# A two-layer attention encoder: latents' first transposes 6 to 7 features later, and a query weight ring of five raw slots with separate lower halves

### Which function is being tuned?

```python
h = rmsnorm(x, norm_g)
proj = h @ w_in
c_q, c_kv, k_r, gate = jnp.split(proj, [Q_RANK, Q_RANK + KV_RANK, Q_RANK + KV_RANK + MLA_ROPE], axis=-1)
q = (rmsnorm(c_q, q_norm_g) @ w_uq).reshape(B, S, MLA_HEADS, MLA_NOPE + MLA_ROPE)
kv = (rmsnorm(c_kv, kv_norm_g) @ w_ukv).reshape(B, S, MLA_HEADS, MLA_NOPE + MLA_V)
q_n = rmsnorm(q[..., :MLA_NOPE], qn_g)
q_r = rope(rmsnorm(q[..., MLA_NOPE:], qr_g), cos, sin)
# ... attention over all keys, then
o = o.reshape(B, S, MLA_WIDTH) * jax.nn.silu(gate)
x = x + o @ w_o          # then a sliding-window layer of the same build
```

### What was edited?

The transposes of tiles 0, 1 and 2 move from features (2, 6), (2, 13) and (3, 8) to (2, 13), (3, 3) and (3, 10), counted as (tile, feature). In Queries the raw blocks get 5 slots of their own, whose next load waits for VectorE's lo of the block 5 before (no longer for TensorE); hi and lo get 4 slots each, which TensorE's use frees; and blocks are rounded 3 steps ahead, not 4. The first x features are rounded in three groups between the weight blocks, not in four. Four small tensors are laid out in another order.

```diff
+        if self.lo_depth is not None:
+            sb(f"{self.name}_raw_place", [P, self.depth, size])
+        self.lo = sb(f"{self.name}_lo", [P, self.lo_depth or self.depth, size], F32R)
...
+    def lo_place(self, n):
+        return self.place_of(n) if self.lo_depth is None else n % self.lo_depth
...
         if n >= self.depth:
-            sp.wait_ge(self.used, n - self.depth + 1)
+            sp.wait_ge(self.used if self.lo_depth is None else self.lo_made, n - self.depth + 1)
...
-        if self.hi_depth < self.depth and n >= self.hi_depth:
+        if (self.hi_depth < self.depth or self.lo_depth is not None) and n >= self.hi_depth:
             act.wait_ge(self.used, n - self.hi_depth + 1)
...
         dve.wait_ge(self.hi_made, n + 1)
+        if self.lo_depth is not None and n >= self.lo_depth:
+            dve.wait_ge(self.used, n - self.lo_depth + 1)
...
-                TURNS = {(2, 6): 0, (2, 13): 1, **{(t, 8): t - 1 for t in range(3, NT)}}
+                TURNS = {(2, 13): 0, (3, 3): 1, (3, 10): 2, **{(t, 8): t - 1 for t in range(4, NT)}}
...
-        self.ws = WeightStream(nc, "query_w", keep["ring"], blocks, 6, early=2)
+        self.ws = WeightStream(nc, "query_w", keep["ring"], blocks, 5, early=2, hi_depth=4, lo_depth=4)
...
-        AHEAD = 4
+        AHEAD = 3
...
-        x_sum, c_sum, r_rows = sb("x_sum", [P, LIVE]), sb("c_sum", [P, LIVE]), sb("r_rows", [P, LIVE])
...
+        x_sum, c_sum, _, c_squares = (sb(n, s) for n, s in (("x_sum", [P, LIVE]), ("c_sum", [P, LIVE]), ("between", [P, ROPE]),
+                                                            ("c_squares", [P, SUB, LIVE])))
+        r_rows = sb("r_rows", [P, LIVE])
...
-        c_squares = sb("c_squares", [P, SUB, LIVE])
```

More of the change, by code:

```diff
@@ L74, with __init__ @@
 class WeightStream:
-    def __init__(self, nc, name, ring, blocks, depth, early=0, hi_depth=None, shift=0):
+    def __init__(self, nc, name, ring, blocks, depth, early=0, hi_depth=None, shift=0, lo_depth=None):
+        self.lo_depth = lo_depth
         self.shift = shift
@@ L86, in place @@
         size = self.raw.shape[-1]
-        self.lo = sb(f"{self.name}_lo", [P, self.depth, size], F32R)
+        if self.lo_depth is not None:
+            sb(f"{self.name}_raw_place", [P, self.depth, size])
+        self.lo = sb(f"{self.name}_lo", [P, self.lo_depth or self.depth, size], F32R)
         self.hi = sb(f"{self.name}_hi", [P, self.hi_depth, size], F32R)
@@ L120, in slot @@
         return (x[:, at, 0:self.size(n)] for x, at in ((self.raw, self.place_of(n)), (self.hi, n % self.hi_depth),
-                                                       (self.lo, self.place_of(n))))
+                                                       (self.lo, self.lo_place(n))))
     def round(self, act, n):
@@ L141, in part @@
         cols = self.blocks[n].shape[2]
-        return (x[:, at, k * cols + a:k * cols + b] for x, at in ((self.hi, n % self.hi_depth), (self.lo, self.place_of(n))))
+        return (x[:, at, k * cols + a:k * cols + b] for x, at in ((self.hi, n % self.hi_depth), (self.lo, self.lo_place(n))))
 def three_passes(nc, to, left, right, first, last, clear=None):
```

### What did one profiled run look like?

The page is one execution under the profiler, slowest core; times in us unless marked ns, Lnnn a source line. Parts: engine busy times, 40 slices in busy tenths (PEclk is TensorE's granted clock), DMA queues, the critical chain, the costliest instruction groups (busy, mean ns, idle before and its releaser), DMA issues. The chain is left out here.

```text
span 937.4 us, 14180 instructions; the slowest of 8 cores (922.3 to 937.4 us)
## 1 busy us (share of the span) xinstructions
PE 865.6 (92%) x5514; PEld 795.7 (85%) x5514; DVE 585.7 (62%) x873; ACT 527.4 (56%) x1099; POOL 161.9 (17%) x267
## 2 busy tenths in 40 slices
PE   4989959998999999999999999969999988889897
PEld 4989959998989899999989998959999866667675
DVE  3444349757785455455555545465777389999965
ACT  4665446565654555555555554544555466777744
POOL 0001013011202332333223232301221020000000
PEclk9899978999999999999999999998888999999989
DMA  8884246674660100001000000065696598889776
GB/s 220 256 259 157 83 155 193 187 213 122 194 192 34 46 23 23 24 24 45 24 23 23 24 24 24 6 219 148 197 290 202 164 300 238 262 271 296 239 209 217
DMA packets 41618, 137.06 MB, mean 146 GB/s; under 512 B 7888, under 2 KB 8336, under 8 KB 39760
## 3 DMA queue, kind: packets, MB, share of 16 engines
q1 hardware_dynamic: 41552, 136.16, 47.5%
HBM read 135.09 MB, written 1.05 MB: 145 GB/s over the span
## 5 line engine op out<-in xcount | busy, mean ns | idle before, releaser
L137 DVE TENSOR_TENSOR second_w_lo<-second_w_raw,second_w_hi 128x1024 fp32r<-128x1024 f32 x136 | 166.8, 1243 | 50.6 <-ACT second_w_hi L130 50.0
L130 ACT ACTIVATE second_w_hi<-second_w_raw 128x1024 fp32r<-128x1024 f32 x136 | 138.1, 1052 | 47.0 <-DMA second_w_raw<-in_second_blocks 23.8
L149 PE MATMUL la_kv<-kv_w_hi,c_hi 128*128 128x256 f32 x512 | 147.5, 288 | 0.5 <-DVE la_v_lo L1320 0.5
L150 PE MATMUL la_kv<-kv_w_lo,c_hi 128*128 128x256 f32 x512 | 144.6, 282 | 0.0
L151 PE MATMUL la_kv<-kv_w_hi,c_lo 128*128 128x256 f32 x512 | 144.6, 282 | 0.0
L159 PE MATMUL q_banks<-q_x_both,q_query_w_hi 128*128 128x384 f32 x320 | 102.2, 388 | 12.4 <-DVE q_x_both L824 6.3
L149 PEld LDWEIGHTS la_kv<-kv_w_hi,c_hi 128*128 128x128 f32 x512 | 97.4, 190 | 1.6 <-DVE la_v_lo L1320 0.7
L150 PEld LDWEIGHTS la_kv<-kv_w_lo,c_hi 128*128 128x128 f32 x512 | 97.7, 191 | 0.9
L151 PEld LDWEIGHTS la_kv<-kv_w_hi,c_lo 128*128 128x128 f32 x512 | 97.6, 191 | 0.0
L149 PE MATMUL kl_banks<-kl_latent_w_hi,kl_x_hi 128*128 128x288 f32 x256 | 79.3, 310 | 14.5 <-DVE kl_latent_w_lo L447 12.7
L159 PE MATMUL sl_banks<-qn,second_w_hi 128*128 128x384 f32 x256 | 81.5, 390 | 3.3 <-PEq L2006 3.3
(11 more groups left out here) (277 smaller groups left out, 2129.6 us busy)
## 6 DMA issues: line engine op xcount, KB each, us to landing
second_w_raw<-in_second_blocks SPq DMA_DIRECT2D x136, 512.0 KB, 6.3
ring<-in_gate_blocks SPq DMA_DIRECT2D x40, 512.0 KB, 4.4
ring<-in_x_rows SPq DMA_DIRECT2D x8, 1024.0 KB, 5.3
kv_w_raw<-in_ukv_blocks SPq DMA_DIRECT2D x16, 512.0 KB, 3.6
x_place<-in_x_tiles SPq DMA_DIRECT2D x6, 1024.0 KB, 6.6
ring<-in_uq_blocks SPq DMA_DIRECT2D x16, 384.0 KB, 3.3
kl_raw<-in_latent_blocks SPq DMA_DIRECT2D x8, 576.0 KB, 13.9
x_place<-in_x_tiles SPq DMA_DIRECT2D x8, 256.0 KB, 13.6
```

Source lines behind the costliest of these rows:

```text
L130: self.nc.scalar.activation(hi, raw, ACT.Copy).then_inc(self.hi_made, 1)
L137: self.nc.vector.tensor_tensor(lo, raw, hi.bitcast(F32), ALU.subtract).then_inc(self.lo_made, 1)
L149: nc.tensor.matmul(to, a_hi, b_hi, start=clear, stop=False, skip_group_check=True)
L150: nc.tensor.matmul(to, a_hi, b_lo, start=False, stop=False, skip_group_check=True)
```

### How long did it take before?

| what | value |
|---|---|
| time, median of 3 runs | 932.79 us |
| time of the profiled execution | 939.17 us |
| its span on the slowest core (core 0) | 937.4 us |
| spans of cores 0 to 3, granted clock | 932.9 to 937.4 us, 0.946 to 0.951 |
| spans of cores 4 to 7, granted clock | 922.3 to 928.0 us, 0.971 to 0.977 |
| PE busy on core 0 | 865.6 us (92%) |
| VectorE busy | 585.7 us (62%) |
| ScalarE busy | 527.4 us (56%) |
| DMA, mean over the span | 146 GB/s |
| DMA share and PE busy, 50 to 75 us | 0.83 and 23.4 of 25 us |
| DMA share and PE busy, 200 to 225 us | 0.49 and 22.3 of 25 us |

### What happened to the run time?

Run time went up by 0.65%.

The kernel became slower: 938.17 us (median of 5 runs) against 932.79 us, 5.4 us between the medians and a ratio of 1.0065 with a 95% interval of 1.0048 to 1.0081, which is +6.1 us (4.5 to 7.6). The forecast was 935.8 us, in a range of 929.5 to 939.5 us. The ratio leaves out one of the five runs, 982.40 us, in which the cores of one die ran at a lower granted clock (0.87 to 0.89).

What follows compares the result with a forecast made beforehand. TensorE was taken to bound both stages, so idle time gained and lost was summed: -1 + 5 - 1.5 + 0.4 = about +3 us, giving 935.8 us, range 929.5 to 939.5.

Steps and rivals of the forecast that it cites:

- One block less in stock: Queries, gate slabs: rounding 3 ahead loses a block's 2.36 us where VectorE is behind, after pairs 2, 5 and 7; 5 us together.
- Earlier loads: Queries: raw slots come free earlier, so ScalarE no longer waits for late query blocks; an estimated 1.5 us comes back.
- First x features in larger groups: Start of Queries: the first x features in groups of five or six delay the start by about 0.4 us.
- Later transposes: KeyLatents: TensorE's wait for normed latents goes, partly given back at the next tile; 0 to 2 us gain, 1 in the middle.
- The way to the other side: Queries gate slabs: late loads feed VectorE's lag, so early loads remove its waits, KeyLatents' first too: 928 us; chance of faster 0.25.

### Why was the prediction right on the side and short on the size?

The measured outcome, +6.1 us (4.5 to 7.6), has two causes. The main one is that weight blocks are rounded 3 plan steps ahead instead of 4: that number alone, put into the kernel before, gave 934.09 us against 929.79, +5.2 us (3.2 to 7.3), and the whole change to Queries without the moved transposes gave +4.2 us (2.4 to 6.0). The second is the later transposes in KeyLatents, +3.0 us alone (2.0 to 4.0). The two do not quite add up (7.2 to 8.2 us by the middles), which the intervals leave room for.

- **One block less in stock, forecast +5 us.** Right in mechanism, and the size came out, though a part of it is one that the forecast did not name. VectorE is behind with sums, norms, rotations and splits in the gate slabs, its chain keeps its pace (7.34 us from one lower half to the second next in both kernels), and at a given place in it the half now made is that of one block earlier. TensorE's waits for lower halves on core 7 grew from 7.6 to 12.4 us, and the stage from 149.3 to 149.8 us (cores 4 to 7) to 153.0 to 155.2. With 4 steps ahead put back into the changed kernel the stage took 150.6 to 151.3 us. The two ends of 153.0 to 155.2 us differ by the clock. In the three kernels that round 3 steps ahead, 9 cores kept a granted clock of 1.0 behind the stage's first 12 us and took 153.0 to 153.1 us; 9 such cores with 4 steps ahead and the old slots took 148.8 to 150.0, so the block itself costs about 3.7 us. On the other 15 cores the clock fell once more, for some 3 us between 214 and 229 us, behind the waits in the gate slab, and the stage took 154.5 to 155.2 us. In the changed kernel core 4 kept its clock (153.0 us) and core 7 did not (155.2 us). The window of core 4, then that of core 7 (PE, PEld, DVE, ACT and POOL busy, then granted clock, DMA share, GB/s):
```profile
224.00:228.00 4.00, 4.00 (x30) 3.87 (x29) 3.94 (x7) 2.20 (x4) 0.00 (x0) 1.00 0.56 141
...
224.00:228.00 4.00, 3.94 (x17) 3.95 (x18) 3.90 (x7) 0.01 (x1) 0.00 (x0) 0.62 0.49 134
```
- **Earlier loads, forecast -1.5 us.** This term was wrong; nothing of it can be seen. ScalarE's 19.4 us of waiting for loads vanished, but ScalarE then waited 20.4 us for TensorE to free one of four slots. The step that failed is the one from a wait that disappears to a gain: ScalarE was not what TensorE waited for, and the same change that freed the loads tied ScalarE's rounding to TensorE's use. With the old late loads and rounding 3 steps ahead, the stage took 153.0 to 154.9 us; with early loads, 153.1 to 155.2. With the clock kept up these are 153.0 to 153.1 us in both.
- **First x features in larger groups, forecast +0.4 us.** As forecast: from the first to the second late matmul of the stage, 5.92 us became 6.31 on core 7. This is within the loss of the 3 steps ahead and not besides it.
- **Later transposes, forecast -1 us (0 to -2).** This term had the wrong sign: +3.0 us. The first half of the step was right. The wait for the first normed latents (up to 4.6 us by core) went away, and it was given back at the next tile, where TensorE waits for x halves that ScalarE makes only behind its squares of tile 2's rows, whose load did not move: on core 5 a wait of 4.55 us inside tile 2 became one of 4.64 us right ahead of tile 3. What the step took for granted is that a wait costs its own length wherever it stands, so that a wait moved from one place to another costs nothing more. In the idle time on core 5 the granted clock fell from 1.0 (2.4 GHz) to 0.5 (1.2 GHz). Before, the matmuls at half clock (52 to 55 us) were those of tile 2, which had time to spare until that load; after, they are tile 3's first ones (61 to 65 us), which have none. From that load to the first query matmul core 5 took 82.74 us before and 85.11 with the transposes moved. The second transpose, too, moved from the slack side of the load to the other, which costs 0.4 us of it. Where 30 unused matmuls filled the idle time, the clock stayed at 1.0 on a core with a late load (57.00 us), the stretch from that load to the first query matmul took 83.19 us, and the kernel 930.79 us against 930.71 of before. By the Trainium skill, "TensorE: Matmul & The Clock Gate", section "HAM oscillation — how this bites in real kernels", a wait for a load between two groups of matmuls can let the second start cold, at a cost of half the time spent at the low clock. The trace agrees: core 5 ran its first 4 us of tile 3 at half clock and took 85.11 us, and a core of the same kernel that waited 3.45 us and kept its clock took 83.19, so 1.92 us were lost.
- **The way to the other side**, that early loads would end VectorE's lag (928 us), did not come: VectorE's lag has other sources than loads. They are its own work, 1.92 us waits for ScalarE's rounding, which are as long in the kernel after though its loads are early, and a 2.08 us wait for GpSimd.

So the sum of +3 us had two terms that should not have been subtracted. Without them it is 5.4 us, close to what was measured, but that would be right by chance: the 5 us of Queries measured 4.2 to 5.2, and the 3.0 us of the transposes were not foreseen at all.

How the loss of the transposes divides is seen in the traces, in the stretch from that load to the first query matmul. Counted are cores on which TensorE waited for tile 3's x halves. In the three kernels with all three transposes moved, the 6 cores that kept their clock took 83.16 to 83.19 us, and the 16 whose clock fell 84.68 to 85.79: the low clock costs 1.5 to 2.6 us. With the second transpose put back ahead of tile 3, the 4 cores that kept their clock took 82.73 to 82.76 us: its late place costs 0.4 us.

What stays open: the kernel with the second transpose put back took 930.95 us against 930.71 (ratio 0.9979 to 1.0024), less than its traces would have it, since 4 of its 8 cores ran tile 3 at the low clock and took 84.25 to 84.93 us; the interval leaves room for 2 us. The traces are one execution each. Nor is the old place always free: in two kernels with the old places, three cores with waits of 4.52 to 5.32 us at the first transpose ran at 0.5 until 56 to 58 us, about when the load landed, and took 84.32 to 84.78 us. And what decides whether the clock falls after such a wait is not shown.

### What carries over to other kernels?

Prefetch distance counts in two currencies: slots, and the position of the refill in the program of an engine that works in order. Here a refill moved one step nearer to its use cost about 3.7 us over the slabs in which that engine is behind, with late loads and with early ones; so look at who makes what the bottleneck waits for, before making its supplies come sooner. And when a wait is only moved, look at what stands behind its new place: a wait that lies ahead of slack pays for the low clock out of that slack, and a wait right ahead of the work that sets the end pays for it in time.

### What did the runs show of the hardware?

Useless matmuls can pay for themselves: about 4 us of them in an idle stretch took the kernel with the moved transposes from a ratio of 1.0032 (1.0021 to 1.0043) to 1.0002 (0.9986 to 1.0018). The length of one wait did not decide on the clock: with the transposes moved alone, core 3 waited 2.27 us at tile 3 and then ran at 0.50 from 58 to 60 us, while core 6 waited 3.45 us and stayed at 1.00.

Cores that run the same program in the same execution differ by what the clock did: with the transposes moved alone, core 6 took 83.19 us from the load of tile 2's rows to the first query matmul at a clock of 1.0 throughout tile 3, and core 5 took 85.11 us. Such pairs price the clock without another run.
